# A hybrid decoder layer on one core: page numbers fetched in pieces, norm remainders on VectorE, four embedding products ahead of the FFN

## The edit

1. `past_rows_in` takes a sample number b. Behind `load(c)`, c = 6 to 13, SP reads the 4 page numbers of sample c-6 and issues its 4 `lpast` DMAs. At step 33 nothing is left. The wait for `tok_out` moves to `first_keys`, which waits for the last exponential instead of the last scores.
2. ACT's wait for `tok_out` moves from the first exponential to jobs 24 and the next `gc`. VectorE waits for the stores of m at memory step 6.
3. a_lo is made by VectorE, right behind the next tile's hn; POOL's `norm_lo` is gone.
4. `emb` 0 to 3 stand ahead of the FFN (so `JF` is 4 higher). The mean square of norm 1 stands ahead of `emb` 2, `deviation(1)` behind `emb` 1 on ACT, and `norm(1)` on VectorE behind the last `wo`. The transposes of p (`p_rows`, line 1399) with p_hi and p_lo move from behind the first FFN pair to behind `wo` 6.
5. `OFF` is made anew for the changed lives.

```diff
--- before.py
+++ after.py
@@ -61,6 +61,7 @@
 JOBS += [("om", KD - 2), ("om", KD - 1)]
 JWO = len(JOBS)
 JOBS += [("wo", i) for i in range(KD)]
+JOBS += [("emb", i) for i in range(KD // 2)]
 JF = len(JOBS)
 
 PARTS = ((0, 8), (8, 16), (16, FT))
@@ -68,8 +69,6 @@
 for part, (t0, t1) in enumerate(PARTS):
     for t in range(t0 + (2 if part else 0), min(t1 + 2, FT)):
         JOBS += [("ua", t), ("ub", t)]
-    if part == 2:
-        JOBS += [("emb", i) for i in range(KD // 2)]
     JOBS += [("down", KD * part + i) for i in range(KD)]
 JOBS += [("emb", i) for i in range(KD // 2, KD)]
 JP = len(JOBS)
@@ -146,22 +145,22 @@
 
 
 OFF = {
-    "xs": 14336, "rows1": 57856, "rows2": 13824, "ws": 7680, "ws_hi": 10752, "ws_lo": 4608, "sq0": 53248, "hn0": 0,
...
+    "xs": 39488, "rows1": 512, "rows2": 0, "ws": 59968, "ws_hi": 28736, "ws_lo": 31808, "sq0": 34880, "hn0": 24128,
...
 }
 
 
@@ -473,25 +472,24 @@
                     sp.wait_ge(tok_copied, TB + b + 1)
                     sp.dma_start(k_rows, kst[0:rows, b, :]).then_inc(tok_out, 16)
 
-            def past_rows_in():
-                sp.wait_ge(past_in, 32)
-                for j in range(NBATCH * PAGES):
-                    page.append(sp.value_load(pages[0:1, j:j + 1], min_val=0, max_val=NPHYS - 1))
+            def past_rows_in(b):
+
+                if b == 0:
+                    sp.wait_ge(past_in, 32)
+                for j in range(PAGES):
+                    page.append(sp.value_load(pages[0:1, b * PAGES + j:b * PAGES + j + 1], min_val=0, max_val=NPHYS - 1))
+                for j in range(PAGES):
+                    sp.dma_start(lpast[:, b, j, :], d["cache_logf"][bass.ds(page[b * PAGES + j], 1), :, 0, :].rearrange("a s h -> (a s) h")).then_inc(lpast_in, 16)
+
+            def first_keys():
                 sp.wait_ge(tok_out, 16 * TB)
-                for b in range(NBATCH):
-                    for j in range(PAGES):
-                        sp.dma_start(lpast[:, b, j, :], d["cache_logf"][bass.ds(page[b * PAGES + j], 1), :, 0, :].rearrange("a s h -> (a s) h")).then_inc(lpast_in, 16)
-
-            def first_keys():
                 sp.wait_ge(qblk_ready, AH + 1)
-                sp.wait_ge(scores_done, 4 * AH)
+                sp.wait_ge(exp_done, 4 * AH)
                 page_rows("cache_k", kp[0], kp_in[0], 0)
 
             def before(step):
                 if step == 3:
                     tokens_out()
-                if step == 33:
-                    past_rows_in()
                 if step == 35:
                     first_keys()
                 if step == 38:
@@ -550,6 +548,8 @@
 
                 for step in STEP_OF.get(c - 3, ()):
                     before(step)
+                if 6 <= c < 6 + NBATCH:
+                    past_rows_in(c - 6)
                 if c == 5:
                     sp.dma_start(c_rows[:], d["state_conv"].rearrange("b l r c -> (b l r) c")).then_inc(conv_rows_in, 16)
                 if c == JWO + 4:
@@ -594,12 +594,6 @@
                     pool.wait_ge(hi_ready, c + 1)
                     pool.tensor_tensor(w_lo[:, c % 3, 0:kt, :], raw[:, c % 3, 0:kt, :], w_hi[:, c % 2, 0:kt, :].bitcast(F32),
                                        ALU.subtract).then_inc(lo_ready, 1)
-
-            def norm_lo(number, rows):
-
-                for k in range(KD):
-                    pool.wait_ge(ahi_ready, KD * number + k + 1)
-                    pool.tensor_tensor(a_lo[:, k, :], rows[:, k % 2, :], a_hi[:, k, :].bitcast(F32), ALU.subtract).then_inc(a_ready, 1)
 
             def step(n):
                 t = n - PROMPT0
@@ -654,16 +648,11 @@
 
             lo(0)
             lo(1)
-            norm_lo(0, hn0)
             for c in range(NJ):
                 steps = STEP_OF.get(c, ())
                 if len(steps) == 2:
                     step(steps[0])
                 lo(c + 2)
-                if c == JF - 1:
-                    norm_lo(1, hn)
-                if c == JP - 1:
-                    norm_lo(2, hn)
                 if steps:
                     step(steps[-1])
 
@@ -735,6 +724,8 @@
                 elif kind == "gc":
                     if i >= 2:
                         evicted(act, c - 3)
+                    else:
+                        act.wait_ge(tok_out, 16 * TB)
                     biased(c, gateC[:, i % 2, :], BG + 2 * KD + i, ACT.Tanh, 0.5)
                 elif kind == "ga":
                     if i >= 2:
@@ -785,8 +776,6 @@
                     act.wait_ge(nmax_ready, t + 1)
                     if h >= 2 and t % 4 == 0:
                         act.wait_ge(pt_done, 4 * (h - 1))
-                    if t == 0:
-                        act.wait_ge(tok_out, 16 * TB)
                     if t >= 4:
                         act.wait_ge(rinv_ready, t - 3)
                     act.activation(probs[:, h % 2, o:o + P * (b + 1)], sc[:, t % 2, 0:P * (b + 1)], ACT.Exp,
@@ -957,14 +946,13 @@
                     step(steps[-1])
                 if c == JF - 1:
                     act.wait_ge(conv_out, 32)
-                    deviation(1)
                     norm_split(1, hn)
                     act.wait_ge(fcols_ready, 1)
-                if c == JP - 3:
-                    deviation(2)
+                if c in (JF - 3, JP - 3):
+                    deviation(1 if c < JF else 2)
                 if c == JP - 1:
                     norm_split(2, hn)
-                if c == JF + 3:
+                if c == JWO + 6:
                     for k in range(PT):
                         act.wait_ge(p_done, k + 1)
                         act.activation(p_hi[:, k, 0:TP], psum[:, 4 + k, :], ACT.Copy)
@@ -1385,30 +1373,29 @@
                 if c_ == JWO:
                     pair_by_tile(c_, mg_ready, lambda k: k + 1)
                 elif c_ == JF:
-                    mean_square(1)
                     pe.wait_ge(f_rows_in, 16)
                     for t in range(FT):
                         last = pe.transpose(psum[:, 4, 16 * t:16 * t + 16], f_rows[:, t * P:(t + 1) * P], ident[0:16, 0:16])
                     last.then_inc(fcols_done, 1)
                     pair_by_tile(c_, a_ready, lambda k: KD + k + 1)
-                    pe.wait_ge(p_rows_in, 16 * TB)
-                    pe.wait_ge(std_ready, 2)
-                    pe.wait_ge(fcols_ready, 1)
-                    for k in range(PT):
-                        for b in range(QB):
-                            pe.transpose(psum[:, 4 + k, b * P:(b + 1) * P], p_rows[:, b, k * P:(k + 1) * P], ident)
-                        pe.transpose(psum[:, 6 + k, 0:TS], p_rows[0:TS, QB, k * P:(k + 1) * P], ident[0:TS, 0:TS]).then_inc(p_done, 1)
                 elif c_ == JP:
                     pair_by_tile(c_, a_ready, lambda k: 2 * KD + k + 1)
                 elif c_ not in (JWO + 1, JF + 1, JP + 1):
-                    if c_ == JP - 2:
-                        mean_square(2)
+                    if c_ in (JF - 2, JP - 2):
+                        mean_square(1 if c_ < JF else 2)
                     half(c_, 0)
                     if len(steps) == 2:
                         step(steps[0])
                     half(c_, 1)
                     if steps:
                         step(steps[-1])
+                    if c_ == JWO + 6:
+                        pe.wait_ge(clast_copied, 1)
+                        pe.wait_ge(p_rows_in, 16 * TB)
+                        for k in range(PT):
+                            for b in range(QB):
+                                pe.transpose(psum[:, 4 + k, b * P:(b + 1) * P], p_rows[:, b, k * P:(k + 1) * P], ident)
+                            pe.transpose(psum[:, 6 + k, 0:TS], p_rows[0:TS, QB, k * P:(k + 1) * P], ident[0:TS, 0:TS]).then_inc(p_done, 1)
                 g = c_ - JP - 1
                 if 0 <= g < 6:
                     if g >= 2:
@@ -1462,11 +1449,15 @@
 
                 dve.wait_ge(std_ready, number + 1)
                 link(dve.reciprocal(rstd[:], rstd[:]))
-                for k in range(KD):
-                    if k >= 2 or number:
-                        dve.wait_ge(a_ready, KD * number + k - 1)
-                    dve.scalar_tensor_tensor(rows[:, k % 2, :], x[:, k, :], cols1[:, gain + k:gain + k + 1], rstd[:],
-                                             ALU.mult, ALU.mult).then_inc(hn_ready, 1)
+                for k in range(KD + 1):
+                    if k < KD:
+                        if k >= 2 or number:
+                            dve.wait_ge(a_ready, KD * number + k - 1)
+                        dve.scalar_tensor_tensor(rows[:, k % 2, :], x[:, k, :], cols1[:, gain + k:gain + k + 1], rstd[:],
+                                                 ALU.mult, ALU.mult).then_inc(hn_ready, 1)
+                    if k:
+                        dve.wait_ge(ahi_ready, KD * number + k)
+                        dve.tensor_tensor(a_lo[:, k - 1, :], rows[:, (k - 1) % 2, :], a_hi[:, k - 1, :].bitcast(F32), ALU.subtract).then_inc(a_ready, 1)
 
             for k in range(KD):
```

(6 more changed lines are left out.)

30 lines of the change are left out of this document (15 added, 15 removed).

## The computation

```python
h = rmsnorm(x, g_mix)                      # norm 0
aq, ak, av, af, mq, mk, mv, mi, mf, mo, cb, cc, cx, ga, gm, gc = split(h @ w_in + b_in)
ya = forgetting_attention(aq, ak, av, log_sigmoid(af), past)
ym = sigmoid(mo) * head_norm(mlstm(mq, mk, mv, mi, log_sigmoid(mf)))
yc = (cb * dwconv3(cc * cx)) @ w_oc
merged = sigmoid(ga) * (ya @ w_oa) + sigmoid(gm) * (ym @ w_om) + sigmoid(gc) * yc
x = x + merged @ w_o
h2 = rmsnorm(x, g_ffn)                     # norm 1
ua, ub = split(h2 @ w_up)
x = x + (silu(dwconv3(ua) + b) * ub) @ w_down
gate = sigmoid(rmsnorm(x, g_ple) @ w_ple_gate)   # norm 2
x = x + gate * (p @ w_ple)                 # p: 256 numbers for each token
y = rmsnorm(x, g_final)
```

## Baseline

| | |
|---|---|
| median of 3 runs | 1555.36 us (1552.92 to 1556.91) |
| the profiled execution | 1548.66 us |
| its span | 1546.9 us |
| PE busy | 1384.6 us, 90% |
| DVE / ACT / POOL busy | 641.2 (41%) / 419.7 (27%) / 492.4 (32%) |
| mean busy share of the DMA engines, by the queue | 38.8% |
| chain that ended last | PE 78%, DMA 6%, DVE 6%, SP 3%, ACT 2%, POOL 2% |
| PE's longest wait | 29.1 us at line 1125, for ACT's pt (line 800) |
| PE waits in the norms' pairs | 26.2 us in 7 waits, for POOL's a_lo (line 602) |

### One profiled run, no edit

The page is one execution under the profiler, slowest core; times in us unless marked ns, Lnnn a source line. Parts: engine busy times, 40 slices in busy tenths (PEclk is TensorE's granted clock), DMA queues, the critical chain, the costliest instruction groups (busy, mean ns, idle before and its releaser), DMA issues.

```text
span 1546.9 us, 21555 instructions
## 1 busy us (share of the span) xinstructions
PE 1384.6 (90%) x9099; PEld 1230.6 (80%) x9099; DVE 641.2 (41%) x845; ACT 419.7 (27%) x725; POOL 492.4 (32%) x279
## 2 busy tenths in 40 slices
PE   4799899894799999889989698799999999999794
PEld 2698777673567677688888698699999999999794
DVE  2400065430010010227637246677751774275665
ACT  2224333331222222232332231132221222122331
POOL 2333154332222211123232233353343333334540
PEclk9899899997899999889999899899999999999897
DMA  5177633241477564152364633222222222223122
GB/s 135 17 81 69 103 54 43 39 48 17 102 154 150 90 105 86 29 53 43 49 116 75 108 70 95 63 58 86 87 84 83 82 82 83 82 62 89 55 69 67
DMA packets 198077, 118.46 MB, mean 77 GB/s; under 512 B 13377, under 2 KB 186697, under 8 KB 197820
## 3 DMA queue, kind: packets, MB, share of 16 engines
q1 hardware_dynamic: 194326, 115.81, 38.8%
q10 hardware_dynamic: 3656, 1.29, 0.4%
HBM read 109.72 MB, written 7.35 MB: 76 GB/s over the span
## 4 chain that ended last, share of the span: by engine, by line
PE 78%; DMA 6%; DVE 6%; SPq 3%; ACT 2%; issue 2%; POOL 2%; ACTq 1%; DVEq 0%
PE psum L1047 20%; PE psum L1048 19%; PE psum L1052 19%; DMA raw<-in_w_in 4%; PE psum L1213 2%; PE psum L1168 2%; DVE hn L1468 1%; PE psum L1134 1%; POOL a_lo L602 1%; PE psum L1116 1%; PE psum L1159 1%; SPq L479 1%; SPq L483 1%; PE psum L1228 1%; PE psum L1082 1%
## 5 line engine op out<-in xcount | busy, mean ns | idle before, releaser
L595 POOL TENSOR_TENSOR w_lo<-raw,w_hi 128x1024 fp32r<-128x1024 f32 (+3 forms) x180 | 396.5, 2204 | 908.1 <-ACT w_hi L716 908.1
L1047 PE MATMUL psum<-a_hi,w_hi 128*128 128x288 f32 x1760 | 495.9, 307 | 16.4 <-ACT gateM L721 7.7
L1048 PE MATMUL psum<-a_lo,w_hi 128*128 128x288 f32 x1760 | 483.1, 300 | 0.0
L1047 PEld LDWEIGHTS psum<-a_hi,w_hi 128*128 128x128 f32 x1760 | 338.8, 193 | 42.0 <-issue 22.5
L1048 PEld LDWEIGHTS psum<-a_lo,w_hi 128*128 128x128 f32 x1760 | 339.6, 193 | 2.0 <-issue 1.9
L716 ACT ACTIVATE w_hi<-raw 128x1024 fp32r<-128x1024 f32 (+3 forms) x180 | 173.2, 963 | 535.6 <-PE psum L1052 340.8
L1052 PE MATMUL psum<-a_hi,w_lo 128*128 128x288 f32 x1760 | 271.0, 296 | 0.0
L1052 PEld LDWEIGHTS psum<-a_hi,w_lo 128*128 128x128 f32 x1760 | 247.9, 190 | 0.1
L1047 PE MATMUL psum<-hid_hi,w_hi 128*128 128x288 f32 x352 | 96.1, 299 | 2.8 <-ACT w_hi L716 2.8
L1048 PE MATMUL psum<-hid_lo,w_hi 128*128 128x288 f32 x352 | 95.7, 297 | 0.0
L1724 DVE TENSOR_TENSOR xT<-psum,xT 128x576 f32<-128x576 f32 x32 | 24.3, 758 | 123.6 <-PE psum L1052 111.4
(11 more groups left out here) (386 smaller groups left out, 1933.8 us busy)
## 6 DMA issues: line engine op xcount, KB each, us to landing
raw<-in_w_in SPq DMA_DIRECT2D x64, 512.0 KB, 8.5
raw<-in_w_up SPq DMA_DIRECT2D x44, 512.0 KB, 3.8
kp<-in_cache_k SPq DMA_DIRECT2D x32, 256.0 KB, 7.5
vp<-in_cache_v SPq DMA_DIRECT2D x32, 256.0 KB, 5.3
raw<-in_w_down SPq DMA_DIRECT2D x16, 512.0 KB, 4.0
xs<-in_x_prompt SPq DMA_DIRECT2D x8, 512.0 KB, 9.7
raw<-in_w_o SPq DMA_DIRECT2D x8, 512.0 KB, 4.1
raw<-in_w_ple_gate SPq DMA_DIRECT2D x8, 512.0 KB, 4.0
```

The source lines that it names most:

```text
L595: pool.tensor_tensor(w_lo[:, c % 3, 0:kt, :], raw[:, c % 3, 0:kt, :], w_hi[:, c % 2, 0:kt, :].bitcast(F32), ALU.subtract).then_inc(lo_read ...
L1047: pe.matmul(dst, w_hi[:, slot, k, :], xhi[:, at_tile[k], cols], start=(k == 0), stop=False)
L1048: pe.matmul(dst, w_hi[:, slot, k, :], xlo[:, at_tile[k], cols], start=False, stop=False)
```

## On the chip

Change in run time: -2.8%.

The changed kernel takes 1512.03 us at the median of four runs (1510.75 to 1513.22), against 1556.13 for before: a ratio of 0.9719 (95% interval 0.9701 to 0.9738). A second set of runs gave 1516.13 against 1553.65, 0.9743 (0.9707 to 0.9780). The forecast was 1513.4. Between the two profiled executions, however, only 35.7 us lie (spans 1546.9 and 1511.2), not the 44.1 of the medians nor the 42.0 of the sum. Both need an account.

The account below looks back on a forecast made before the run. TensorE, busy 90% of the span, bounds the kernel, so only its idle or slow-clock time can be gained. Terms 29.2 + 3.3 + 1.8 + 1.0 + 6.7 = 42.0 off 1555.4 give 1513.4 us, range 1503 to 1528.

Parts of the forecast that it names:

- fetch out of step 33: Bulk fetch spread behind load(6) to load(13): TensorE's 29.07 us wait on pt goes; gain 29.2 us, bounds 20 and 31.
- token stage: ScalarE no longer waits for token stores before evicting cx; raw tile 17 then sets the time; gain 3.3 us, bounds 0 and 6.7.
- norm 0, from the reciprocal on: Remainders on VectorE: pair starts 0.7 us earlier and ends near 69.7; gain 1.8 us, bounds 0.7 and 3.8.
- FFN front (from ahead of p's transposes) and last downs: Four emb products fill TensorE's idle time while norm 1 is made; gain 6.7 us, bounds 4 and 9.
- norm 2: Remainders on VectorE, possibly held beside POOL's w_lo; taken as half a tile, gain 1.0 us, bounds -2.4 and 3.
- the 1.7 us left for a late raw tile 35: Fetch stage: allowance taken off the fetch gain because keys and tiles 34 and 35 land near 370.5.
- queue question: Whether small issues behind a weight load hold SP: one hold assumed, 6.7 us a piece against a 6.36 job, nothing lost.
- Rival A: SP falls behind in the first jobs, pieces 1.6 to 2.7 us late eight times; 1523 to 1531 us; chance 0.10.
- T + 14.8: First FFN pair's forecast start, T being the last wo job's end; before it was T + 15.4.
- rival D: VectorE held by POOL at two or three tiles of each norm; 1518 to 1520 us; chance 0.70 together with main case.

Follow-up runs that it names:

- fetch_eights: Changed kernel with the fetch in four pieces of 8 value loads and 8 DMAs behind load(6) to load(9): 1527.5 us, 0.9853 of before.
- emb_back: Changed kernel with emb 0 to 3, norm 1's steps and p's transposes back at their old places, a_lo still on VectorE: 1518.87 us, 0.9766 of before.
- a_lo_pool: Changed kernel with the remainders a_lo made on POOL again, hn alone on VectorE: 1518.75 us, 0.9820 of before.
- rows_first: Changed kernel with one wait added, so POOL makes w_lo of job 56 only after VectorE's memory rows: 1510.6 us, 0.9742 of before.

## Afterwards

### Why the prediction was right

Each term against the same stretch of the two traces:

| step | predicted | in the traces |
|---|---|---|
| fetch out of step 33 | 29.2 | 30.8 |
| token stage | 3.3 | 2.8 |
| norm 0, from the reciprocal on | 1.8 | 1.1 |
| FFN front (from ahead of p's transposes) and last downs | 6.7 | 4.3 |
| norm 2 | 1.0 | 1.8 |
| memory rows, the wait | not seen | -2.0 |
| slow matmuls behind the memory rows | 0 | -2.8 |
| all other stretches, net | 0 | -0.3 |
| sum | 42.0 | 35.7 |

The five terms of the sum gave 40.8 of the 42.0 forecast. The rest of the difference to 35.7 is the wait for the memory rows, which the sum did not have; the slow matmuls behind them, by which the two executions of before differ as well; and a small net of the other stretches, in which up to 1.8 us come and go.

The fetch term was short by the 1.7 us left for a late raw tile 35. It was not late: the keys left at 358.69 in 1.92 us, and the matmul at 363.47 has no wait ahead of it. The choice in the queue question was right too. I had bounded four small issues behind a load by one hold (6.7 a piece) and by the keys (8.41 for the issues alone); the pieces took 4.7 to 6.0. Rival A did not come, and fetch_eights shows that the margin was real but thin: 0.4 to 1.7 us a piece. The rule from the Trainium skill (DMA: Bandwidth & Descriptors, section "Issuing engines are not separate DMA queues"), by which initiating a DMA is small beside the DMA itself, fits these rows as little as those of before: 4 issues of 4 KB hold SP 1.9 to 2.9 us, eight in a row 6.5 to 8.0.

In norm 0 the start was right and the pair's length was mis-sized. I let the pair start 0.7 earlier by the shorter a_lo. It starts at 55.39 instead of 55.65, but VectorE also began hn later, for a reason ahead of it (it was 0.4 late in the squares of x already). First before, then the changed kernel:

```profile
52.49 1.55 DVE L1468 SCALAR_TENSOR_TENSOR hn<-xT,cols,rstd 128x576 f32<-128x576 f32 x2
```

```profile
52.92 1.55 DVE L1456 SCALAR_TENSOR_TENSOR hn<-xT,cols,rstd 128x576 f32<-128x576 f32 x2
```

From hn to the pair it takes 3.16 us in before and 2.47 now, 0.7 less. The pair itself is 0.4 shorter, not 1.1: with VectorE at 1.52 us a tile TensorE never waited again, but it ran longer at the lower clock at the pair's start (0.56 from 55.39 to 62, and 0.66 in before from 55.65 to 62).

In the token stage the chain was right up to w_lo (raw 17, hi, lo). Its last link was not: I had TensorE's half job there, and what TensorE waited for was POOL's two divisions behind w_lo (2.27 us). With the landing 1.2 us later than in before (197.94 and 196.72), TensorE went on at 203.73 and not at 202.3.

In the FFN the embs went into the gaps, the wait behind the pair is there (1.16 us, forecast about 1), and the one ahead of the last downs is 4.1 (forecast 3.6). Two steps failed, and with the 0.5 at the downs they make the term 4.3 instead of 6.7. The first is the pair's start, T + 14.8. From the start of the last wo job to the pair are 21.98 us in both traces (983.60 to 1005.58, 955.23 to 977.21), which with a job of 6.36 makes T + 15.6 in both, so nothing of the 0.6 came: lo(JF+1), late by the embs, now stands beside VectorE's first two hn.

```profile
972.54 2.34 POOL L595 TENSOR_TENSOR w_lo<-raw,w_hi 128x1024 fp32r<-128x1024 f32 x1 [0.15 <-ACT w_hi L705]
...
972.91 3.31 DVE L1456 SCALAR_TENSOR_TENSOR hn<-xT,cols,rstd 128x576 f32<-128x576 f32 x2
```

They took 1.55 in before. That is the mechanism of rival D on hn, not on a_lo. The second is the pair's length. I had it without the stretch at the lower clock at its start, 14.3 us; the stretch is there and longer, and the pair took 15.5 (15.8 in before). The windows of before and of the changed kernel, columns as in rows 1:

```profile
1005.58:1012.00 6.42, 6.42 (x37) 6.42 (x38) 4.89 (x4) 1.70 (x3) 4.03 (x3) 0.74 0.01 3
```

```profile
977.21:984.00 6.79, 6.79 (x32) 6.79 (x33) 6.65 (x10) 2.74 (x4) 0.00 (x0) 0.59 0.00 0
```

emb_back and a_lo_pool divide the 4.3 us nearly without a rest: 2.9 for the embs, 1.3 for the remainders of norm 1.

The lock on VectorE (rival D) did not come for a_lo: in norms 1 and 2 POOL's w_lo ends before the first remainder, and in norm 0 none runs. The two hn of norm 2 took 3.63 again, as in the earlier trace rows. The rule that the prediction cites for it from the Trainium skill (SBUF — State Buffer, section "Who interferes with whom"), that a VectorE instruction with two SBUF inputs and a GpSimd instruction that reads SBUF hold each other off for a whole instruction, decided at a place that the sum had not looked at: the memory rows, where 0.3 us of order between two engines became 2.0 us of waiting. The trace agrees there with the rule, and rows_first confirms it by taking the overlap away.

That 1513.4 came within 1.4 us of 1512.0 is partly luck: the traces say 35.7 for the sum of 42.0, and the medians 44.1 and 37.5. The 8.4 us between 44.1 and 35.7 come from where the two profiled executions stood, to 0.1: that of before 7.5 us under its median (1548.66 and 1556.13), that of the changed kernel 1.0 above (1513.04 and 1512.03). The second profiled execution of before took 3 us less than the median of its own runs. Landings and stretches at the lower clock differ between executions of one kernel, 2.8 us of them behind the memory rows; where the rest lies is open.

### What to carry to other kernels

A block of many small DMAs on the queue that also issues the weights is paid for in full where somebody waits for the next weight, and costs nothing if cut into pieces that fit into the queue's idle time between two loads; the limit is the job's length, and going over it by 3 to 5 us a piece cost 15.9 us at once. Large stores want the same: 2.3 MB issued together held back two weight tiles, and of the three edits tried, neither the later k stores nor the later small stores helped, only spreading them did. And a sum over the places that an edit touches misses those that it only shifts: here 2.0 us at the memory rows. Where executions of one kernel lie 1% apart, compare starts of the same instruction in two traces; and when an edit shifts two engines against each other, look for short VectorE instructions on the critical path that a long GpSimd one may catch.

### What the runs showed of the hardware

A subtraction of 4 x 64 numbers on VectorE took 0.21 us when it started 0.01 to 0.02 us ahead of a GpSimd subtraction of 128 x 1024, and 2.25 when it started 0.29 behind it. Eight DMAs of 4 KB behind a weight load hold SP for 6.5 to 8.0 us, four hold it for 1.9 to 2.9: more than twice for twice as many. And the same 512 KB weight tile at the same place of one unchanged kernel landed after 8.1 us in one execution and after 10.0 in another.
